# Gated linear attention: a tile's first products moved to 64x64 quadrants of TensorE

**Profiler page.** The page is one execution under the profiler, slowest core; times in us unless marked ns, Lnnn a source line. Parts: engine busy times, 40 slices in busy tenths (PEclk is TensorE's granted clock), DMA queues, the critical chain, the costliest instruction groups (busy, mean ns, idle before and its releaser), DMA issues. The chain is left out here.

```text
span 2189.9 us, 27800 instructions
## 1 busy us (share of the span) xinstructions
PE 2134.6 (97%) x10672; PEld 1766.7 (81%) x10672; DVE 1180.9 (54%) x1353; ACT 881.4 (40%) x1390; POOL 784.0 (36%) x639
## 2 busy tenths in 40 slices
PE   7999999999999999999999999999999999999997
PEld 7888888888888777778777888878888888888885
DVE  7644444458685355552345555354954444446787
ACT  7433333335453544432322344333633333335444
POOL 1764646474461000000231100001184646547364
PEclk9999999999999999999999999999999999999998
DMA  4332323386462011112131251042142323339544
GB/s 145 113 118 97 135 97 116 129 282 220 139 181 96 19 28 31 31 25 77 59 96 59 93 174 60 11 154 87 40 144 97 135 96 116 116 123 332 181 128 173
DMA packets 138309, 249.06 MB, mean 114 GB/s; under 512 B 11393, under 2 KB 76946, under 8 KB 132546
## 3 DMA queue, kind: packets, MB, share of 16 engines
q1 hardware_dynamic: 138178, 247.29, 34.3%
HBM read 182.18 MB, written 62.98 MB: 112 GB/s over the span
## 5 line engine op out<-in xcount | busy, mean ns | idle before, releaser
L1722 PE MATMUL ps<-xc,wg 128*128 128x512 f32 x1176 | 457.6, 389 | 2.7 <-issue 2.7
L1723 PE MATMUL ps<-xc,wg 128*128 128x512 f32 x1176 | 457.5, 389 | 0.0
L1724 PE MATMUL ps<-xc,wg 128*128 128x512 f32 x1176 | 457.5, 389 | 0.0
L2372 DVE TENSOR_TENSOR d_op<-d_raw,d_op 128x1024 fp32r<-128x1024 f32 (+1 forms) x154 | 220.8, 1465 | 114.4 <-ACT d_op L1199 113.9
L1722 PEld LDWEIGHTS ps<-xc,wg 128*128 128x128 f32 x1176 | 220.8, 188 | 49.0 <-issue 3.5
L1724 PEld LDWEIGHTS ps<-xc,wg 128*128 128x128 f32 x1176 | 220.8, 188 | 45.8
L1723 PEld LDWEIGHTS ps<-xc,wg 128*128 128x128 f32 x1176 | 220.8, 188 | 45.7
L1733 PE MATMUL ps<-d_op 128*128 128x512 f32 x616 | 240.1, 390 | 0.5 <-DVE d_op L2372 0.5
L1735 PE MATMUL ps<-d_op 128*128 128x512 f32 x616 | 239.7, 389 | 0.0
L1734 PE MATMUL ps<-d_op 128*128 128x512 f32 x616 | 239.7, 389 | 0.0
L1199 ACT ACTIVATE d_op<-d_raw 128x1024 fp32r<-128x1024 f32 (+1 forms) x154 | 140.4, 935 | 188.9 <-DMA d_raw<-in_w_ff_down 67.0
(11 more groups left out here) (341 smaller groups left out, 4168.2 us busy)
## 6 DMA issues: line engine op xcount, KB each, us to landing
w_raw<-in_w_ff_gate SPq DMA_DIRECT2D x22, 1024.0 KB, 6.7
w_raw<-in_w_ff_up SPq DMA_DIRECT2D x22, 1024.0 KB, 5.3
hid_dram<-hid SPq DMA_DIRECT2D x22, 1024.0 KB, 4.6
sums_dram<-h_sums SPq DMA_DIRECT2D x22, 1024.0 KB, 3.9
d_raw<-in_w_ff_down SPq DMA_DIRECT2D x88, 256.0 KB, 5.1
d_raw<-sums_dram SPq DMA_DIRECT2D x88, 256.0 KB, 3.5
d_raw<-hid_dram SPq DMA_DIRECT2D x66, 256.0 KB, 5.0
raw<-in_w_mix_in SPq DMA_DIRECT2D x24, 512.0 KB, 3.9
```

What stands on the lines that cost most here:

```text
L1722: mm(acc, hi, x_hi, start=STARTS[q] and k == 0, stop=False, skip_group_check=True)
L1723: mm(acc, hi, x_lo, start=False, stop=False, skip_group_check=True)
L1724: last = mm(acc, lo, x_hi, start=False, stop=k == 3, skip_group_check=True)
L2372: op = ve.tensor_tensor(lo, src, f32(hi), ALU.subtract)
```

**Old kernel.**

| what | value |
|---|---|
| runs of the kernel before | 2194.56, 2189.11, 2195.03 us (median 2194.56) |
| profiled execution, its own time | 2191.67 us |
| span of its instructions | 2189.9 us |
| mean granted TensorE clock | 0.992 |
| PE busy, share of the span | 2134.6 us, 97% |
| DVE, ACT, POOL busy | 54%, 40%, 36% |
| GLA first products, first and last start | 1066.9 and 1206.1 us |

**Computes.**

```python
qc = to_chunks(q) * (dk ** -0.5)
b = jnp.cumsum(to_chunks(log_a), axis=3)
q_dec = qc * jnp.exp(b)
k_inv = kc * jnp.exp(-b)
att = jnp.where(causal, jnp.einsum('bhncd,bhnsd->bhncs', q_dec, k_inv), 0.0)   # scores inside a chunk
o_intra = jnp.einsum('bhncs,bhnse->bhnce', att, vc)
kv = jnp.einsum('bhncd,bhnce->bhnde', kc * jnp.exp(b_last - b), vc)            # keys-values of a chunk
def step(state, inp):
    dec, kv_n = inp
    return dec[..., None] * state + kv_n, state
o = o_intra + jnp.einsum('bhncd,bhnde->bhnce', q_dec, s_prev)
```

**Modification.**

`gla_first(i)` is written anew. The scores of a head are now two products of 64x64, one for each chunk, so that only the blocks on the diagonal are made: 8 products of 64 partitions, 64 weight columns and 64 moving columns. The even heads go to bank 0, the odd heads to bank 1, and the two chunks to output partitions 0 to 63 and 64 to 127. Then come the keys-values of both chunks, shaped as before, now chunk 0 into bank 0 and chunk 1 into bank 1. The two waits in the middle are gone, and every product of the step takes a 64x64 quadrant of the array; four products in a row take the four quadrants. On DVE `keep_att` reads the smaller blocks from both banks, with the same 64x256 elements in each of its two copies, and waits for the keys-values as well; `next_state` reads from the new place.

```diff
@@ gla_first(i), PE
-                for s in range(2):
-                    rows = slice(s * GLA_C, s * GLA_C + GLA_C)
-                    wait(pe, att_done, 2 * i + s if s else 0)
-                    for h in (s, s + 2):
-                        qd, ki = (S[rows, i, o + P * (h // 2):o + P * (h // 2) + P] for o in (QD, KI))
-                        last = mm(ps[:, 0, tile_of(h)], ki, qd, start=True, stop=True)
-                    last.then_inc(att_done, 1)
-                    if 2 * i + s == 15:
-                        break
-                    wait(pe, kv_done, 2 * i + s if s else 0)
-                    for h in range(4):
-                        g, c = h // 2, h % 2 * GLA_C
-                        last = mm(ps[c:c + GLA_C, 1, (2 * s + g) * P:(2 * s + g + 1) * P],
-                                  S[rows, i, KD + P * g + c:KD + P * g + c + GLA_C], S[rows, i, 512 + P * h:512 + P * h + P],
-                                  start=True, stop=True)
-                    last.then_inc(kv_done, 1)
+                for g in range(2):
+                    for s in range(2):
+                        rows = slice(s * GLA_C, s * GLA_C + GLA_C)
+                        for r in range(2):
+                            rr = slice(r * GLA_C, r * GLA_C + GLA_C)
+                            qd, ki = (S[rows, i, o + P * g + r * GLA_C:o + P * g + (r + 1) * GLA_C] for o in (QD, KI))
+                            last = mm(ps[rr, s, g * GLA_C:(g + 1) * GLA_C], ki, qd, start=True, stop=True)
+                        if g:
+                            last.then_inc(att_done, 1)
+                for g in range(2):
+                    for s in range(1 if i == NT - 1 else 2):
+                        rows = slice(s * GLA_C, s * GLA_C + GLA_C)
+                        for c in range(2):
+                            h, cc = 2 * g + c, slice(c * GLA_C, c * GLA_C + GLA_C)
+                            last = mm(ps[cc, s, (2 + g) * P:(3 + g) * P],
+                                      S[rows, i, KD + P * g + c * GLA_C:KD + P * g + (c + 1) * GLA_C],
+                                      S[rows, i, 512 + P * h:512 + P * h + P], start=True, stop=True)
+                        if g:
+                            last.then_inc(kv_done, 1)
@@ keep_att(i), DVE
                 dve.wait_ge(att_done, 2 * i + 2)
+                dve.wait_ge(kv_done, min(2 * i + 2, 15))
-                    op = ve.tensor_copy(att_t[i % 2][rr, :, rr], cols4(ps[rr, 0, :])[:, :, rr])
+                    op = ve.tensor_copy(att_t[i % 2][rr, :, rr].rearrange("p (g s) c -> p g s c", s=2),
+                                        ps[rr, 0:2, 0:P].rearrange("p s (g c) -> p g s c", c=GLA_C))
@@ next_state(i), DVE
-                        kv = ps[:, 1, (2 * r + g) * P:(2 * r + g + 1) * P]
+                        kv = ps[:, r, (2 + g) * P:(3 + g) * P]
```

**Forecast.** PE's matmul queue, busy for 97% of the span, was taken as the bound. Saving 11.0 us in `gla_first` less 1.7 for the clock gave 9.3, so 2192.6 − 9.3 = 2183.3 us, range 2178 to 2192.

**Outcome.** Run time went down by 0.56%.

The changed kernel takes 2178.52 us (median of four runs, 2175.48 to 2179.41) against 2191.86 for the kernel before (median of four runs): ratio 0.9944, interval 0.9931 to 0.9956. By this ratio it is 12.3 us less (9.6 to 15.1 by the interval; the two medians lie 13.3 apart), faster by more than 0.3%. Timed once more beside the experiments, it gave 0.9954 (0.9941 to 0.9966). The forecast was 9.3 us less; the time lies inside the stated range, 0.5 us above its lower end.

A forecast was written before the change was run, and what follows sets the result against it.

The forecast's parts named there:

- The step: One `gla_first` on PE: 0.82 us instead of 2.45, or instead of 1.87 in tile 7.
- one entry and one exit: Ends of a `gla_first`: 0.05 us for first weights not loaded ahead, 0.09 for leaving the tiling, replacing four losses.
- Case A: `gla_first` on PE: four quadrants overlap as summed; 2183.3 us, own range 2179 to 2187, chance 0.47.
- A2: `gla_first` on PE: four quadrants slow each other by a third; a step 1.05 us, whole 2184.9, chance 0.15.
- B: `gla_first` on PE: upper and lower partitions take turns; a step 1.50 us, whole 2185.9, chance 0.20.
- C: `gla_first` on PE: each move between partition halves costs like a tiling change; no change, 2192.6 us, chance 0.10.
- D: `gla_first` on PE: records go singly, 64 columns costing as much as 128; slower, 2201.5 us, chance 0.04.
- Tile 2: Behind `gla_first(2)`: the 1.63 us saved is lost as PE's wait for DVE's eighth weight piece grows from 0.53 to 2.16.
- The other tiles: `gla_first` outside tile 2: 1.63 us saved in six tiles, 1.05 in tile 7, 0.14 more in tile 3; 11.0 together.
- missing change of tiling: Entry of `gla_first(3)`: it follows a 64x64 product of `gla_out`, so no new tiling, 0.14 us more saved.
- DVE: DVE's wait in tiles 0 and 1: released about +1.0 us from the step's start instead of +2.0.
- The clock: Behind tile 2's 2.16 us idle time: 3.4 us of half clock, 1.7 us lost, bounds 0 and 3.4.

The follow-up runs named there:

- whole-scores run: Changed kernel with scores whole again as 64x128 blocks, even heads in bank 0, odd in bank 1, no wait between; 2182.13 us, a step 1.24 us.
- early step: Changed kernel with tile 2's `gla_first` moved ahead of the last gate projection instead of behind it; 2178.01 us, one run.
- wait by pieces: Changed kernel with the first output tile waiting for each weight piece ahead of its products, instead of all eight at once; 2171.85 us, one run.
- output grouped: Changed kernel with the output step's products sorted by tiling; part of the sum is missing from its output; 2177.01 us, one run.
- halves in turn: Changed kernel with all products on the upper 64 partitions listed first, then all on the lower; 2176.30 us, a step 0.88 us.

**Why the prediction was right, and where it was off.**

*The step.* Predicted 0.82 us, measured 0.83. Each term holds to 0.01: rounds of four 64-column records at 0.06, rounds of four keys-values records at 0.11, one entry and one exit. Case A is shown by the starts in fours; A2 (rounds a third longer), B, C and D are not what happened. The whole-scores run shows that the smaller blocks are the lesser part of the gain, 0.41 of 1.62 us; the rest comes without them, from the overlap of the halves and the two parts fewer.

*Tile 2.* Predicted that its whole saving is lost in a wait of 2.16 us; measured 2.14. The early step and the wait by pieces show the reason: ACT's and DVE's chain behind `gr_tile(7)`, 3.52 us from ACT's start to the output tile in all versions that wait for the eighth piece at once.

*The other tiles.* Predicted 11.0 us less in the stretch, measured 10.86: 1.61 in each of tiles 0, 1, 4, 5 and 6, 1.77 in tile 3, 1.04 in tile 7, together 10.9. Tile 3 shows the missing change of tiling as forecast (1.63 + 0.14). No other wait of PE in the stretch grew: the wait ahead of `out_tile(2, 7)` is 0.54 in both.

*DVE.* Released 1067.65 − 1066.55 = 1.10 us after the step's start, +1.0 forecast; its longest wait there fell from 3.9 to 2.9.

*The clock, the step that was off.* I took 1.7 us off for half clock behind the idle time of 2.16. It did not come in the changed kernel's profile, nor in its second one; that term was 0 in both, and it is the whole difference between the 9.3 forecast and the stretch's 10.9. The rule that I had read from four idle times of one execution does not hold: 2.14 us of idle time at the same place was followed by full clock twice and by half clock once (output grouped), 2.09 by full clock (halves in turn), 3.12 by half clock (step early). In the changed kernel's own profile the idle time of 1.91 us at 760.15, the counterpart of the 1.90 in the earlier trace rows, was followed by full clock from 760.20 to 763.60. And the idle time of 1.87 us in the cross attention, which lost the clock in the kernel before, did not in the piece-by-piece run:

```profile
1415.78 0.33 PE L2117 MATMUL ps<-ident,mem_p 128*128 128x128 f32 x1 [1.87 <-DVE mem_p L2671]
```

```profile
1415.80:1422.60 6.80, 5.18 (x29) 4.17 (x30) 5.87 (x15) 5.08 (x11) 0.00 (x0) 1.00 0.01 2
```

The same idle time in the same piece of code falls on either side from one execution to the next. What decides it is not settled by these runs; in a forecast it is a chance with a price of 1.7 us or more (half of 3.4), not a term.

*The whole.* The time came out 4.8 us below the 2183.3 forecast. 1.6 of this is the GLA stretch, the clock term above; 0.7 is the kernel before, taken at 2192.6 and measured at 2191.86; the other 2.5 don't lie in the stretch of the profiled executions, and no run here explains them. The change's own 10.9 us lie inside the interval (9.6 to 15.1), so I don't assign the rest to it. That the time stayed inside the range by 0.5 us owes something to luck; that the mechanism was right does not.

**What to carry to other kernels.**

Small products paid here when neighbours went to different quadrants and kept one tiling: a step's 32 records took 0.83 us where 24 larger ones in four parts took 2.45. Count the changes of tiling first. On this path one cost 0.14 us at the keys-values (0.05 + 0.09), 0.20 at the 64x128 scores (0.64 − 4 × 0.11) and 0.15 on average in the output step (six fewer saved 0.89). Then sort products by shape: that was worth another 6.6 us (155.39 − 148.83) in a step that the change had left alone. And follow each saving to the next wait behind it: one of eight steps gave nothing until that wait was split by pieces.

**What the runs showed of the hardware.**

Quadrants don't keep to the order of the list. With the halves listed one after the other a step took 0.88 us, not 1.5. In these kernels the two halves of the input partitions write to different banks while they overlap; whether they overlap in one bank no run here shows. In tile 3 of the changed kernel, records of `gla_first` start ahead of records of `gla_out` that stand before them in the list:

```profile
1126.42 0.33 PE L2025 MATMUL ps<-states,S 64*64 64x128 f32 x2
1126.43 0.33 PE L1997 MATMUL ps<-S 64*64 64x64 f32 x4
1126.58 0.28 PE L2025 MATMUL ps<-states,S 64*64 64x128 f32 x2
```

A wait of PE for its own latest products cost 0.34 us inside one tiling (1.17 − 0.83), about twice a change of tiling.
